# Rotary embedding by partition exchanges and GpSimd in a three-layer fp32 kernel

**Trace summary.** The page is one execution under the profiler, slowest core; times in us unless marked ns, Lnnn a source line. Parts: engine busy times, 40 slices in busy tenths (PEclk is TensorE's granted clock), DMA queues, the critical chain, the costliest instruction groups (busy, mean ns, idle before and its releaser), DMA issues.

```text
span 1859.5 us, 28324 instructions
## 1 busy us (share of the span) xinstructions
PE 1774.6 (95%) x11768; PEld 1426.3 (77%) x11768; DVE 956.5 (51%) x1642; ACT 535.3 (29%) x1082; POOL 701.0 (38%) x333
## 2 busy tenths in 40 slices
PE   8999998999889989889999999999998999999999
PEld 5678777877766767767888888877786688888887
DVE  6676247666646355665656561133334366565411
ACT  3111113444323445543322220034223332222100
POOL 4343101000244132135655554452224475555542
PEclk9999999999899999999999999998999899999999
DMA  5222130000132321122332323221112123232332
GB/s 172 79 80 88 32 103 3 3 2 2 59 115 73 112 85 63 40 91 70 102 102 91 103 92 101 93 94 46 62 53 68 57 93 102 93 100 94 99 100 70
DMA packets 43505, 143.54 MB, mean 77 GB/s; under 512 B 5305, under 2 KB 7115, under 8 KB 43250
## 3 DMA queue, kind: packets, MB, share of 16 engines
q1 hardware_dynamic: 43378, 141.73, 23.3%
HBM read 139.07 MB, written 4.08 MB: 77 GB/s over the span
## 4 chain that ended last, share of the span: by engine, by line
PE 63%; DVE 5%; ACT 3%; issue 1%; POOL 1%; DVEq 0%; ACTq 0%; POOLq 0%
PE all_p_bank L206 19%; PE all_p_bank L207 18%; PE all_p_bank L208 18%; DVE l_sc L2478 1%; PE all_p_bank L2177 1%; PE all_p_bank L2390 1%; PE all_p_bank L2153 1%; DVE l_mx L2484 1%; PE all_p_bank L2419 0%; PE all_p_bank L2857 0%; PE all_p_bank L1904 0%; PE all_p_bank L2852 0%; DVE b_whi L180 0%; PE all_p_bank L2839 0%; POOL b_wlo L187 0%
## 5 line engine op out<-in xcount | busy, mean ns | idle before, releaser
L187 POOL TENSOR_TENSOR b_wlo<-b_raw,b_whi 128x1024 fp32r<-128x1024 f32 x238 | 580.6, 2443 | 782.7 <-DVE b_whi L180 778.8
L206 PE MATMUL all_p_bank<-b_hi,b_whi 128*128 128x512 f32 x1248 | 507.6, 407 | 11.4 <-issue 6.1
L207 PE MATMUL all_p_bank<-b_lo,b_whi 128*128 128x512 f32 x1248 | 489.6, 392 | 0.0
L208 PE MATMUL all_p_bank<-b_hi,b_wlo 128*128 128x512 f32 x1248 | 489.5, 392 | 0.0
L180 DVE CAST b_whi<-b_raw 128x1024 fp32r<-128x1024 f32 x238 | 186.2, 789 | 447.8 <-PE all_p_bank L208 430.3
L206 PEld LDWEIGHTS all_p_bank<-b_hi,b_whi 128*128 128x128 f32 x1248 | 236.5, 189 | 80.1 <-issue 25.4
L208 PEld LDWEIGHTS all_p_bank<-b_hi,b_wlo 128*128 128x128 f32 x1248 | 236.2, 189 | 51.0
L207 PEld LDWEIGHTS all_p_bank<-b_lo,b_whi 128*128 128x128 f32 x1248 | 236.5, 189 | 50.3 <-issue 5.1
L206 PE MATMUL all_p_bank<-f_mhi,b_whi 128*128 128x512 f32 x352 | 136.9, 389 | 0.0
L207 PE MATMUL all_p_bank<-f_mlo,b_whi 128*128 128x512 f32 x352 | 136.9, 389 | 0.0
L208 PE MATMUL all_p_bank<-f_mhi,b_wlo 128*128 128x512 f32 x352 | 136.9, 389 | 0.0
(11 more groups left out here) (452 smaller groups left out, 2667.1 us busy)
## 6 DMA issues: line engine op xcount, KB each, us to landing
b_raw<-in_w_up SPq DMA_DIRECT2D x88, 512.0 KB, 3.6
b_raw<-in_w_down SPq DMA_DIRECT2D x44, 512.0 KB, 3.7
b_raw<-in_w_in SPq DMA_DIRECT2D x32, 512.0 KB, 3.7
b_raw<-in_w_out SPq DMA_DIRECT2D x24, 512.0 KB, 3.7
b_raw<-in_w_gla SPq DMA_DIRECT2D x22, 512.0 KB, 3.6
b_raw<-in_w_diff SPq DMA_DIRECT2D x20, 512.0 KB, 3.7
b_raw<-in_w_mem SPq DMA_DIRECT2D x8, 512.0 KB, 3.8
all_x<-in_x SPq DMA_DIRECT2D x8, 256.0 KB, 5.4
```

The lines of the kernel that those rows point to most:

```text
L187: self.nc.gpsimd.tensor_tensor(self.lo[:, n % SLOTS, :], self.raw[:, n % RAWS, :], self.hi[:, n % SLOTS, :].bitcast(F32), ALU.subtract).th ...
L206: nc.tensor.matmul(acc, lhsT=left[0], rhs=right[0], start=first, stop=False)
L207: nc.tensor.matmul(acc, lhsT=left[0], rhs=right[1], start=False, stop=False)
L208: return nc.tensor.matmul(acc, lhsT=left[1], rhs=right[0], start=False, stop=last)
```

**Timings so far.**

| what | value |
|---|---|
| median of three runs | 1861.16 us (1857.23 to 1862.93) |
| the profiled execution's own time | 1861.29 us |
| span of the profile | 1859.5 us |
| granted TensorE clock, mean | 0.978 |
| TensorE busy | 1774.6 us (95%) |
| TensorE weight loads busy | 1426.3 us (77%) |
| VectorE busy | 956.5 us (51%) |
| ScalarE busy | 535.3 us (29%) |
| GpSimd busy | 701.0 us (38%) |
| chain of waits that ended last | TensorE 63%, VectorE 5%, ScalarE 3%, GpSimd 1% |

**Task.**

```python
def partial_rope(t, pos):
    half = ROPE_DIM // 2
    inv = ROPE_THETA ** (-jnp.arange(half, dtype=jnp.float32) / half)
    ang = pos.astype(jnp.float32)[:, None] * inv[None, :]
    cos, sin = jnp.cos(ang), jnp.sin(ang)
    tr = t[..., :ROPE_DIM].astype(jnp.float32)
    t1, t2 = tr[..., :half], tr[..., half:]
    rot = jnp.concatenate([t1 * cos - t2 * sin, t2 * cos + t1 * sin], axis=-1).astype(t.dtype)
    return jnp.concatenate([rot, t[..., ROPE_DIM:]], axis=-1)
...
    k_cmp = compress_blocks(kvh(kc), pos_k, w1_k, w2_k)
    v_cmp = compress_blocks(kvh(vc), pos_v, w1_v, w2_v)
    s_cmp = jnp.einsum('bgrsd,bgcd->bgrsc', qh, k_cmp) * SCALE
...
    q_rot = partial_rope(qh, pos)
    ks_blk = partial_rope(kvh(ks), pos).reshape(B, NSA_KV, n_sel, SEL_BLOCK, HEAD_DIM)
...
    kw_pad = jnp.pad(partial_rope(kvh(kw), pos), pad)
```

**Modification.** The swap products are gone. 24 transfers from SBUF to SBUF (four for each tile, 8 partitions of 512 values each) write the exchanged features into six zeroed buffers `turned`, and GpSimd computes all three operations of a rotation. The signs are now in the `sin` table. The query scale moves into the evacuation of the projection, so the softmax no longer applies it. The first two rotations stand behind `inputs` in the list, and `inputs` no longer waits for them. The buffer `plain` has another place.

```diff
     jobs = [CT_KS, CT_KW, CT_Q, CT_Q + 1, CT_Q + 2, CT_Q + 3]
-    order = [("rope", 0, 0), ("rope", 1, 0), ("gates", 0, 0), ("inputs", 0, 0), ("inputs", 1, 0)]
+    order = [("gates", 0, 0), ("inputs", 0, 0), ("inputs", 1, 0), ("rope", 0, 0), ("rope", 1, 0)]
...
-    order += [("values", 0, 0), ("scores", 0, 0), ("scores", 1, 0), ("rope", 2, 0), ("softmax", 0, 0),
-              ("rope", 3, 0), ("turn", 0, 0), ("rope", 4, 0), ("turn", 1, 0), ("rope", 5, 0), ("read", 0, 0), ("read", 1, 0)]
+    order += [("values", 0, 0), ("scores", 0, 0), ("scores", 1, 0), ("rope", 2, 0), ("rope", 3, 0), ("softmax", 0, 0),
+              ("rope", 4, 0), ("turn", 0, 0), ("rope", 5, 0), ("turn", 1, 0), ("read", 0, 0), ("read", 1, 0)]
...
+        sp.wait_ge(self.s_blank, 6)
+        for n, tile in enumerate(self.jobs):
+            for r0 in (0, HD):
+                for a, b in ((r0, r0 + 8), (r0 + 8, r0)):
+                    sp.dma_start(m.turned[n][a:a + 8, :], m.ct[b:b + 8, tile, :]).then_inc(self.i_turned[n], 16)
         sp.dma_start(m.mask_add[:, :, :], k["cmp_maskadd"]).then_inc(self.i_ma, 16)
         sp.dma_start(m.mask[:, :, :], k["cmp_mask"]).then_inc(self.i_mm, 16)
...
             if what == "gates":
                 pool.wait_ge(*self.projected)
+                for turned in m.turned:
+                    nc.gpsimd.memset(turned[:, :], 0.0).then_inc(self.s_blank, 1)
...
-                nc.tensor.matmul(b[2 + n % 2][:, :], lhsT=m.swap[:, :], rhs=m.ct[:, self.jobs[n], :], start=True, stop=True
-                                 ).then_inc(self.s_sw, 1)
...
+    def rope(self, pool, n):
+        nc, m, x = self.nc, self.m, self.m.ct[:, self.jobs[n], :]
         if n == 0:
-            dve.wait_ge(*self.projected)
-            dve.wait_ge(self.i_cos, 16)
-            dve.wait_ge(self.i_sin, 16)
+            pool.wait_ge(self.i_cos, 16)
+            pool.wait_ge(self.i_sin, 16)
+        pool.wait_ge(self.i_turned[n], 64)
         if n >= 2:
-            dve.wait_ge(self.s_rot, n - 1)
+            pool.wait_ge(self.s_rot, n - 1)
+        nc.gpsimd.tensor_tensor(m.t1[:, n % 2, :], x, m.cos[:, :], ALU.mult).then_inc(self.s_t1, 1)
+        nc.gpsimd.tensor_tensor(m.t2[:, n % 2, :], m.turned[n][:, :], m.sin[:, :], ALU.mult).then_inc(self.s_t2, 1)
+        pool.wait_ge(self.s_t1, n + 1)
+        pool.wait_ge(self.s_t2, n + 1)
         if n == 2:
-            dve.wait_ge(self.s_hid, 2)
...
+            pool.wait_ge(self.s_cs, 1)
+        nc.gpsimd.tensor_tensor(x, m.t1[:, n % 2, :], m.t2[:, n % 2, :], ALU.add).then_inc(self.s_rot, 1)
...
+                self.nc.vector.scalar_tensor_tensor(out=out, in0=acc, scalar=job.scale, in1=row, op0=ALU.mult, op1=ALU.mult
+                                                    ).then_inc(self.s_evd, 1)
```

More of the change, by code:

```diff
@@ L711, in __init__ @@
         self.pr = at("n", x, "pr", [P, 4, T])
-        self.plain = at("n", x, "plain", [2 * CMP_N, 2, CMP_H])
         self.en, self.vtok = at("f", x + 8192, "en", [P, 4, T]), at("n", x + 8192, "vtok", [P, 4, NCH, CH])
@@ L727, in __init__ @@
         self.mb = at("a", s.at, "mb", [P, 2, NCH, CH])
+        self.plain = at("n", s.at, "plain", [2 * CMP_N, 2, CMP_H])
         self.s, self.s1, self.tmp = s.sb("s", [P, 2, 4, CH]), s.sb("s1", [P, 4, CH]), s.sb("tmp", [P, 4, CH])
@@ L737, in __init__ @@
         self.w2, self.hid = s.sb("w2", [P, 2, 2, P]), s.sb("hid", [P, 2, 2, 2 * CMP_N])
-        self.swap, self.vc = s.sb("swap", [P, P]), s.sb("vc", [P, 2, HD])
+        self.vc = s.sb("vc", [P, 2, HD])
+        self.turned = [Shelf(nc, f"l1t{i}", where).sb("turned", [P, T])
+                       for i, where in enumerate((a + 4096, a + 6144, *range(a + 20480, a + 28672, 2048)))]
         self.xp = at("x", a + 36864, "xp", [P, 2, 2, CMP_N, CMP_B // 2])
@@ L764, in __init__ @@
         self.projected, self.values = projected, values
-        self.i_cos, self.i_sin, self.i_swap, self.i_pos, self.i_w2, self.i_ma, self.i_mm = sems(
-            nc, "nsa", "icos", "isin", "iswap", "ipos", "iw2", "ima", "imm")
+        self.i_cos, self.i_sin, self.i_pos, self.i_w2, self.i_ma, self.i_mm = sems(
+            nc, "nsa", "icos", "isin", "ipos", "iw2", "ima", "imm")
+        self.i_turned = sems(nc, "nsa", *(f"iturned{i}" for i in range(6)))
         self.i_other = sems(nc, "nsa", "iother0", "iother1")
         self.i_w1 = sems(nc, "nsa", "iw10", "iw11", "iw12", "iw13")
-        (self.s_sw, self.s_t1, self.s_t2, self.s_rot, self.s_gs, self.s_gt, self.s_gate, self.s_xp, self.s_h, self.s_plain, self.s_ht, self.s_hid,
+        (self.s_blank, self.s_t1, self.s_t2, self.s_rot, self.s_gs, self.s_gt, self.s_gate, self.s_xp, self.s_h, self.s_plain, self.s_ht, self.s_hid,
          self.s_kv, self.s_kc, self.s_zero, self.s_cs, self.s_d, self.s_mx, self.s_e, self.s_n, self.s_tr, self.s_pt, self.s_co,
-         self.s_o) = sems(nc, "nsa", "sw", "t1", "t2", "rot", "gs", "gt", "gate", "xp", "h", "plain", "ht", "hid", "kv", "kc", "zero", "cs",
+         self.s_o) = sems(nc, "nsa", "blank", "t1", "t2", "rot", "gs", "gt", "gate", "xp", "h", "plain", "ht", "hid", "kv", "kc", "zero", "cs",
                           "d", "mx", "e", "n", "tr", "pt", "co", "o")
@@ L782, in begin @@
         sp.dma_start(m.sin[:, :], k["sin"]).then_inc(self.i_sin, 16)
-        sp.wait_ge(*self.slot_free)
-        sp.dma_start(m.swap[:, :], k["swap"]).then_inc(self.i_swap, 16)
         sp.wait_ge(*self.projected)
@@ L811, in gpsimd @@
             if what == "rope":
[L812 to L815, removed]
+                self.rope(pool, n)
             if what == "gates":
                 pool.wait_ge(*self.projected)
+                for turned in m.turned:
+                    nc.gpsimd.memset(turned[:, :], 0.0).then_inc(self.s_blank, 1)
                 nc.gpsimd.memset(m.vc[:, :, :], 0.0).then_inc(self.s_zero, 1)
@@ L828, in tensor @@
         for what, n, i in self.order:
[L829 to L838, removed]
-                nc.tensor.matmul(b[2 + n % 2][:, :], lhsT=m.swap[:, :], rhs=m.ct[:, self.jobs[n], :], start=True, stop=True
-                                 ).then_inc(self.s_sw, 1)
             if what == "gates":
+                pe.wait_ge(*self.projected)
                 pe.wait_ge(self.s_gs, 1)
-                pe.wait_ge(self.s_t2, 2)
                 for t in range(TT):
@@ L884, in tensor @@
                 pe.wait_ge(self.s_n, 5)
-                pe.wait_ge(self.s_t2, 3 + n)
+                pe.wait_ge(self.s_kc, 1 + n)
                 for h in range(4 * n, 4 * n + 4):
@@ L891, in tensor @@
                 pe.wait_ge(self.s_pt, 2)
-                pe.wait_ge(self.s_t2, 6)
                 for h in range(8):
@@ L970, in scalar @@
                 act.wait_ge(self.s_d, 4)
-                nc.scalar.activation(m.sc[:, :, 0:CMP_N], m.sc[:, :, 0:CMP_N], ACT.Exp, scale=HD ** -0.5).then_inc(self.s_e, 1)
+                nc.scalar.activation(m.sc[:, :, 0:CMP_N], m.sc[:, :, 0:CMP_N], ACT.Exp).then_inc(self.s_e, 1)
             if what == "unit":
@@ L988, in scalar @@
                 act.wait_ge(self.s_tr, n + 1)
+                act.wait_ge(self.s_t2, 2)
                 nc.scalar.activation(m.pt[:, 4 * n:4 * n + 4, :], self.b[2 + n][:, :].rearrange("p (h q) -> p h q", h=4), ACT.Copy
@@ L999, in vector @@
         for what, n, i in self.order:
-            if what == "rope":
-                self.rope(dve, n)
             if what == "gates":
@@ L1024, in vector @@
                 dve.wait_ge(self.s_o, 1)
+                dve.wait_ge(self.s_t2, 6)
                 for t in range(2 * n, 2 * n + 2):
@@ L1037, in vector @@
             yield
-    def rope(self, dve, n):
-        nc, m = self.nc, self.m
-        scale = 1.0 if n < 2 else HD ** -0.5
+    def rope(self, pool, n):
+        nc, m, x = self.nc, self.m, self.m.ct[:, self.jobs[n], :]
         if n == 0:
-            dve.wait_ge(*self.projected)
-            dve.wait_ge(self.i_cos, 16)
-            dve.wait_ge(self.i_sin, 16)
+            pool.wait_ge(self.i_cos, 16)
+            pool.wait_ge(self.i_sin, 16)
+        pool.wait_ge(self.i_turned[n], 64)
         if n >= 2:
-            dve.wait_ge(self.s_rot, n - 1)
-        if n == 2:
-            dve.wait_ge(self.s_hid, 2)
[L1050 to L1054, removed]
+            pool.wait_ge(self.s_rot, n - 1)
[3 more added lines that the diff above has]
+        pool.wait_ge(self.s_t2, n + 1)
+        if n == 2:
+            pool.wait_ge(self.s_cs, 1)
+        nc.gpsimd.tensor_tensor(x, m.t1[:, n % 2, :], m.t2[:, n % 2, :], ALU.add).then_inc(self.s_rot, 1)
     def inputs(self, dve, kv):
@@ L1059, in inputs @@
             dve.wait_ge(self.i_pos, 16)
-            dve.wait_ge(self.s_rot, 2)
+            dve.wait_ge(*self.projected)
         for cross in range(2):
@@ L2536 @@
     fresh: bool
+    scale: float = 1.0
 class Projection:
@@ L2562, in take, with features @@
         return [self.banks[i] for i in b], waits
-    def features(self, n, src, base, width, outs, row):
```

(22 more changed lines are left out.)

**Outcome.** Slower: a run takes 0.61% more time than it did.

The changed kernel took 1870.32 us, median of four runs (1869.77 to 1874.98), beside 1859.81 us of the kernel before (four runs, 1857.23 to 1862.93): a ratio of 1.0061, 95% interval 1.0043 to 1.0078. It is 10.5 us slower; the forecast was 1860.5 us with a range up to 1867.

A forecast was written before the change was run, and what follows sets the result against it. The prediction took layer one's opening, from about 229 us, as bound by TensorE and 270 to 296 us by VectorE. It summed +4.6 (DMA queue) - 4.3 - 1.0 = -0.7 us on 1861.2: 1860.5 us, range 1855 to 1867.

The forecast's parts named there:

- 4.6 us lost in the DMA queue: Layer one's compressed attention: 24 exchanges ahead of the second compression weights delay TensorE 2.9 to 6.3 us, likeliest 4.6.
- 4.3 gained from VectorE: Stretch 270 to 296 us: four rotations leave VectorE, eight operations at 0.60 us, 4.8 us, of which 4.3 counted.
- 1.0 gained at the opening: Compressed attention from about 229 us: two swap products leave TensorE, four operations leave VectorE; 1 us of gain allowed.
- the forecast's -0.7: Whole kernel: predicted net change in us, the sum +4.6 - 4.3 - 1.0, on 1861.2 us.

**Why the prediction was wrong.**

The forecast was 4.6 us lost in the DMA queue, 4.3 gained from VectorE, 1.0 gained at the opening: no change. Measured was 10.5 us slower. The main cause is that TensorE reached the second half of the compression 8.7 us late (257.38 us for 248.70), by two delays that run side by side, each of which makes most of it alone, and by a clock that fell with them. With both delays undone (the old order of steps, and the exchanges issued behind the second weights) and TensorE's gap filled with dead products, the first product on the second weights started 20.3 us behind the end of the projection, as in the kernel before (29.0 in the changed kernel). The step that failed first is the one that called the opening a gain of 1 us; the second is the one that let VectorE keep its 4.3 us; the queue's 4.6 us was the right step, sized too small.

**The queue: the mechanism was right, the size too small.** The forecast took 0.45 to 0.59 us for each of the 24 exchanges, 10.8 to 14.2 us together, from copies of 64 partitions and small loads. They took 16.61 us, 0.69 each on average, though they move only 16 KB. Part of the error is that 0.59 us is how long one such copy takes, and 0.64 us what it takes from one start to the next (230.38 and 231.02 us in the kernel before); the exchanges mostly took 0.62 and 0.67. The second weights were issued at 253.07 us, and their product started 4.3 us later. With the steps put back into the old order and nothing else, only this delay was left: TensorE stood 6.74 us waiting for exactly this load and its product started at 258.13, 9.4 us later than before the change, where the forecast had 2.9 to 6.3.

**The opening: the step that failed.** The forecast counted what leaves TensorE and VectorE ahead of the compression and allowed 1 us of gain. It did not ask in which order VectorE would now meet its work. Each engine runs its list in program order; with the two rotations out of the first places, the block inputs came ahead of the copies that empty the scan's PSUM banks. VectorE waited 3.03 us for a small load, which had landed by the time VectorE came to it in the kernel before. TensorE waited 5.05 us for the copy behind it, and the first compression product started 5.2 us late. A removed wait let an engine run into a later one, with needed work queued behind it.

**The clock: not in the forecast.** The swap products that were removed had filled time in which TensorE otherwise waits. Without them TensorE was idle for about 5 us, and the granted clock between 229 and 250 us was 0.76 instead of 1.00; partly at its lower level, 1.2 GHz for 2.4, 16 passes that take 3.72 us took 5.53. With order and queue both put right the kernel took 1861.7 us and still showed the fall (0.84, and 6.56 us for those passes). Four products of 128x512 that nobody reads, two at the start of the stage and two ahead of the first compression product, brought the clock to 1.00, the passes to 3.72 us and the kernel to 1858.4 us. The Trainium skill, "TensorE: Matmul & The Clock Gate", section "What's actually happening", says that the throttled clock is the default and that activity releases it; by that rule removed work can cost time, and the traces agree.

**Each delay hides the other.** Counted from the end of the projection, the second weights' product started 20.3 us later in the kernel before and 29.0 in the changed one. With the order undone it was 29.9, with the exchanges issued behind the weights 26.4, with both 23.8, and with the gap filled as well 20.3. Whoever repairs one finds little or nothing gained in this stretch and may take it for harmless.

**VectorE's saving: real, but given back to GpSimd.** The forecast priced GpSimd's three operations per tile as free because GpSimd had little else to do. The stretch from the compressed scores to the first read product took 29.62 us before the change and 28.67 after it, so 1.0 us of the 4.3 was left. With both delays undone and GpSimd's four query rotations thinned to 8 of 512 columns (the rest left unrotated) it took 24.63 us; with full rotations it took 29.25. The difference came as longer VectorE operations: a subtraction with both inputs in SBUF took 1.65 us beside GpSimd and 0.68 us without it, while an addition with one input in PSUM took 0.67 us in either case. The whole kernel went from 1861.7 to 1855.5 us, 6.2 us. In the changed kernel itself the same thinning gave 5.3 us, of which its trace shows 0.8 up to the first read product. The Trainium skill, "SBUF — State Buffer", section "SBUF: two separate sides", says that VectorE and GpSimd arbitrate for a pair of SBUF ports as an exclusive lock: of a VectorE operation with two SBUF inputs and a GpSimd operation that reads SBUF, the one that starts first holds the pair for its whole length. The traces agree: the 1.65 us subtraction began beside a GpSimd operation and ended 0.54 us behind it, and the GpSimd operation after that took 1.70 us instead of 1.26. The trace of the kernel before had it too: a VectorE addition of two SBUF inputs took 1.75 us for 0.68 beside one of GpSimd's sums. So the lost time was foreseeable from that trace and from the operands in the diff.

**The sum again.** In the profiled executions the changed kernel was 7.7 us behind at the first read product (303.41 us for 295.71), and 6.2 us behind at 310 us, since the kernel before had one more rotation behind that product. This 6.2 us is shown and takes the place of the forecast's -0.7. The other 4 us of the median (3 against the 1861.2 us that the kernel before took over 31 later runs) lie behind it, where the instructions are the same. The same VectorE operations in the kernel before and, below each, in the changed one:

```profile
419.31 0.50 DVE L1111 TENSOR_TENSOR all_p_bank<-all_p_bank,all_causal 128x128 f32<-128x128 f32 x2 [2.09 <-PE all_p_bank L931]
425.49 0.50 DVE L1102 TENSOR_TENSOR all_p_bank<-all_p_bank,all_causal 128x128 f32<-128x128 f32 x2 [2.09 <-PE all_p_bank L923]
...
441.62 0.42 DVE L1529 TENSOR_TENSOR l1a_tmp<-all_p_bank,l1a_s 128x256 f32<-128x256 f32 x1 [0.35 <-PE all_p_bank L1277]
453.78 0.42 DVE L1520 TENSOR_TENSOR l1a_tmp<-all_p_bank,l1a_s 128x256 f32<-128x256 f32 x1 [0.35 <-PE all_p_bank L1268]
```

The lag is still 6.2 us at 419 us and 12.2 us at 442 us, and between 425 and 440 us the granted clock was 0.50 in the changed kernel and 0.92 in the kernel before. In this execution, then, the later clock cost some 6 us. The three others were 4 to 5 us shorter and have no trace, so for the median the place of its last 4 us is inferred. This part also moves by itself: the kernel before took 1854.3 us at a mean clock of 0.980 and 1870.8 at 0.974 in two of its own runs, and the kernel with only the exchanges moved gained 8 us of which its trace shows some 2.5 ahead of the attention. Yet all four runs of the changed kernel had a mean clock of 0.975 or less, and only three of those 31 runs of the kernel before. Whether and how the change brings the later clock down is not shown and stays open.

**What to carry to other kernels.**

When an operation leaves an in-order engine, read what that engine will meet next and what stands behind it, and do the same for every queue into which transfers are inserted: a delay is fixed only when all that run beside it are. Before moving elementwise work to GpSimd, look for VectorE operations in the same stretch that read two SBUF operands; an idle GpSimd is not free for them. And a product that fills TensorE's wait may be worth more as work than its removal saves.

**What the runs showed of the hardware.**

- A copy of 8 partitions by 2 KB held the issuing queue no shorter than one of 64 partitions by 2 KB: 0.62 us (median), 0.67 from start to start, for 0.60 and 0.64. The price of an exchange between partitions was the issue, not the bytes.
- Four more products of 128x512 made the kernel 3.3 us faster (1861.7 to 1858.4 us).
- VectorE and GpSimd operations of two SBUF inputs ran one after the other and not at once: 0.68 us became 1.65, and 1.26 became 1.70. A VectorE operation with one input in PSUM kept its 0.67 us beside GpSimd.
- The same kernel's runs differed by 16.5 us (1854.3 to 1870.8 us), the longest at mean clocks of 0.973 and 0.974 and the shortest at 0.980.
